# The last stage of the gated-DeltaNet head moved into the next head, in a hybrid decoder layer on one core

### Which function is being tuned?

```python
h = rmsnorm(x, norm1_w)
proj = h @ w_in
qkv, new_buf = causal_conv(concat([qg, kg, vg]), conv_buf, conv_w)
s_gdn, og = gdn_chunked(q, k, v, beta, g, s_gdn, chunk)
s_hg,  oh = hgrn2_chunked(qh, kh, vh, gh, s_hg, chunk)
def gated_head_norm(o, z, w):
    y = o * lax.rsqrt(jnp.mean(o * o, axis=-1, keepdims=True) + EPS)
    return y * w.astype(jnp.float32) * jax.nn.silu(z.astype(jnp.float32))
mix = concat([gated_head_norm(og, zg, gdn_norm_w), gated_head_norm(oh, zh, hg_norm_w)])
x = x + mix @ w_out
u = jax.nn.relu(rmsnorm(x, norm2_w) @ w_up)
x = x + (u * u) @ w_down
```

### What does the change do?

The GDN stage `out` (the sums over the head dimension for its norm on TensorE, logarithm and exponential on ScalarE, and the two products of the gated norm on VectorE) leaves position 61 of its own head and becomes the stage `gdn_out` at position 2 of the next head; for head 7 it opens the drain. The 32 GDN stages that were spread over positions 25 to 57 are spread over 25 to 63. Three HGRN2 stages move by one position (`gates` 0 to 3, `conv_in` 5 to 6, `gates_b` 8 to 9). ScalarE's two waits for evacuations in `gates` become one. In the drain the first split belongs to `gdn_out`, and the second stays with `gates`.

```diff
--- before.py
+++ after.py
@@ -68,7 +68,7 @@
 MIX_GROUPS = [(0, 4), (4, 7), (8, 12), (12, 15)]
 UB = [0, 1, 2, 4, 5, 6, 7]
 BLOCK_AT = [2, 3, 0, 1, 4, 5]
-SPLITS = {"gates": (0,), "gates_b": (2,), "turn_v": (3,), "turn_k": (4,), "stw": (5,), "diag": (6,), "l1": (7,), "l2": (8,),
+SPLITS = {"gdn_out": (0,), "gates_b": (2,), "turn_v": (3,), "turn_k": (4,), "stw": (5,), "diag": (6,), "l1": (7,), "l2": (8,),
           "l4": (9,), "l16": (10,), "l32": (11,), "l64": (12,), "o": (13, 14), "out": (15,)}
 F_ORDER = ([f"{i}_{k}" for k in range(KP - 1) for i in range(3)]
            + ["0_7", "1_7", "3a", "2_7", "3b", "4", "5a", "5b", "6"])
@@ -172,9 +172,8 @@
 T_STEPS = [f"{s}{b}" for b in INV[:-1] for s in ("p", "tp", "t")]
 GDN_STAGES = {"gates": 0, "norms": 14, "rows": 15, "scores": 20, "turn_v": 21, "turn_k": 22, "ws0": 23, "turn_r0": 24,
               **spread(["t1"] + T_STEPS + ["p64", "tp64", "vn0", "st0"]
-                       + [f"{s}_{c}" for c in range(1, NW) for s in ("ws", "vn", "st")], 25, 57),
-              "out": 61}
-HG_STAGES = {"gates": 0, "conv_in": 5, "gates_b": 8, "turn_v": 10, "turn_k": 18, "stw": 20, "diag": 22,
+                       + [f"{s}_{c}" for c in range(1, NW) for s in ("ws", "vn", "st")], 25, 63)}
+HG_STAGES = {"gdn_out": 2, "gates": 3, "conv_in": 6, "gates_b": 9, "turn_v": 10, "turn_k": 18, "stw": 20, "diag": 22,
              **spread([f"l{b}" for b in LEVELS] + ["o", "out", "st0"], 24, 58)}
 
 START_PE = ["conv_rows", "vec_rows"] + [f"turn{k}" for k in range(KT)] + ["rstd", "cols"]
@@ -1092,7 +1091,9 @@
             def hg(stage, h, next_first):
 
                 W = lambda steps, name: steps.wait(pe, name, h)
-                if stage == "conv_in":
+                if stage == "gdn_out":
+                    gdn("out", h, False)
+                elif stage == "conv_in":
                     if next_first is not None:
                         conv_in(next_first, False)
                 elif stage in ("gates", "gates_b"):
@@ -1462,10 +1463,11 @@
             def hg(stage, h):
                 W = lambda steps, name: steps.wait(act, name, h)
                 done = hact.done
-                if stage == "gates":
-                    act.wait_ge(s_evac, h * 8 + 7)
+                if stage == "gdn_out":
+                    gdn("out", h, False)
+                elif stage == "gates":
+                    act.wait_ge(s_evac, h * 8 + 9)
                     done(A(hf[:, :], hf[:, :], ACT.Exp, scale=-1.0), "exp")
-                    act.wait_ge(s_evac, h * 8 + 9)
                     done(A(ho[:, :], hz[:, :], ACT.Exp, scale=-1.0), "zexp")
                     gdve.wait(act, "y", h)
                     W(hdve, "clamp")
@@ -1540,10 +1542,10 @@
             hi(OUT_U0 + 1, (OUT_U0 + 1) % RAW)
             for st in HG_STAGES:
                 hg(st, HEADS - 1)
+                if st == "gates":
+                    split_hi(1)
                 for n in SPLITS.get(st, ()):
                     split_hi(n)
-                if st == "gates":
-                    split_hi(1)
                 if st in ("l8", "l16"):
                     u_ = OUT_U0 + (2 if st == "l8" else 3)
                     hi(u_, u_ % RAW)
```

### What did one profiled run look like?

The page is one execution under the profiler, slowest core; times in us unless marked ns, Lnnn a source line. Parts: engine busy times, 40 slices in busy tenths (PEclk is TensorE's granted clock), DMA queues, the critical chain, the costliest instruction groups (busy, mean ns, idle before and its releaser), DMA issues.

```text
span 3076.0 us, 52468 instructions
## 1 busy us (share of the span) xinstructions
PE 2976.6 (97%) x22024; PEld 2922.0 (95%) x22024; DVE 2035.4 (66%) x2820; ACT 1204.5 (39%) x1522; POOL 320.2 (10%) x433
## 2 busy tenths in 40 slices
PE   7999999999999999978999999999998999999998
PEld 7999999999999999978999999999998999999998
DVE  5556464637374656454458777777778888878885
ACT  4333333333233333333344444444445444444454
POOL 5110101020111010101110000000000000000011
PEclk9999999999999999988999999999999999999999
DMA  7233464523232324234325444444548666666665
GB/s 211 57 80 67 75 67 54 87 59 86 52 83 60 77 61 82 60 112 136 108 83 156 140 150 148 143 157 137 162 145 270 192 197 191 197 196 194 187 200 186
DMA packets 513499, 392.61 MB, mean 128 GB/s; under 512 B 16400, under 2 KB 483040, under 8 KB 513264
## 3 DMA queue, kind: packets, MB, share of 16 engines
q1 hardware_dynamic: 461664, 268.86, 35.6%
q0 software_dynamic: 22832, 88.39, 7.9%
q10 hardware_dynamic: 28768, 32.00, 3.6%
HBM read 304.87 MB, written 84.33 MB: 127 GB/s over the span
## 4 chain that ended last, share of the span: by engine, by line
PE 85%; DVE 9%; ACT 3%; issue 2%; DMA 1%; POOL 0%; DVEq 0%; ACTq 0%; POOLq 0%
PE main L1228 39%; PE main L883 27%; PE mx L1228 6%; PE mx L1126 2%; DVE w_lo L1765 1%; PE mx L1027 1%; PE mx L1035 1%; PE mx L943 1%; PE mx L959 1%; DVE tmp L1873 1%; PE mx L986 1%; PE mx L1069 1%; PE mx L994 1%; PE mx L1133 0%; PE mx L1007 0%
## 5 line engine op out<-in xcount | busy, mean ns | idle before, releaser
L883 PE MATMUL main<-h_hi,w_hi 128*128 128x296 f32 (+1 forms) x2592 | 615.0, 319 | 19.0 <-DVE h_lo L2162 9.6
L1228 PE MATMUL main<-forms_a,w_hi 128*128 128x288 f32 x3072 | 618.7, 297 | 8.6 <-DVE forms_a L2340 4.7
L1228 PE MATMUL main<-forms_b,w_hi 128*128 128x288 f32 x3072 | 614.0, 295 | 6.9 <-DVE forms_b L2340 4.9
L883 PE MATMUL main<-h_lo,w_hi 128*128 128x296 f32 (+1 forms) x2592 | 569.4, 301 | 0.0
L883 PE MATMUL main<-h_hi,w_lo 128*128 128x296 f32 (+1 forms) x2592 | 568.3, 301 | 0.0
L1228 PEld LDWEIGHTS main<-forms_a,w_hi 128*128 128x128 f32 x3072 | 497.7, 190 | 9.5 <-issue 9.3
L1228 PEld LDWEIGHTS main<-forms_b,w_hi 128*128 128x128 f32 x3072 | 492.1, 188 | 8.3 <-issue 5.5
L1228 PE MATMUL main<-forms_a,w_lo 128*128 128x288 f32 x1536 | 456.6, 297 | 0.0
L1228 PE MATMUL main<-forms_b,w_lo 128*128 128x288 f32 x1536 | 452.2, 294 | 0.0
L883 PEld LDWEIGHTS main<-h_hi,w_hi 128*128 128x128 f32 x2592 | 419.7, 193 | 31.1 <-DVE w_lo L1765 10.2
L883 PEld LDWEIGHTS main<-h_lo,w_hi 128*128 128x128 f32 x2592 | 426.8, 191 | 0.0
(11 more groups left out here) (382 smaller groups left out, 3684.0 us busy)
## 6 DMA issues: line engine op xcount, KB each, us to landing
w_raw<-in_w_in SPq DMA_DIRECT2D x130, 512.0 KB, 8.2
w_raw<-in_w_up SPq DMA_DIRECT2D x128, 512.0 KB, 4.1
w_raw<-in_w_down SPq DMA_DIRECT2D x100, 512.0 KB, 4.4
u_forms<-ub POOLq DMA_DIRECT2D x32, 1152.0 KB, 6.7
z<-x_scratch SPq DMA_DIRECT2D x32, 576.0 KB, 7.6
x_scratch<-z POOLq DMA_DIRECT2D x31, 576.0 KB, 3.1
stage<-u_forms ACTq DMA_DIRECT2D x30, 576.0 KB, 4.0
w_raw<-in_w_out SPq DMA_DIRECT2D x32, 512.0 KB, 3.9
```

Of the source, the lines that this page charges most:

```text
L883: ins = mm(out[:, half, :], w[:, ring, k, :], x[:, kx, half * width:half * width + width], start=first and n == 0, stop=last_ and n == 2)
L1228: ins = mm(out, w[:, k, :], x[:, kx, :], start=i in (0, 1, 3) and k == 0 and n == 0, stop=k == KP - 1 and n == 2, skip_group_check=True)
```

### How fast was the old version?

| what | value |
|---|---|
| time, median of 3 runs | 3077.74 us (3073.07 to 3081.22) |
| the profiled execution's own time | 3077.74 us |
| span of the profile | 3076.0 us |
| TensorE (PE) busy | 2976.6 us (97%) |
| VectorE (DVE) busy | 2035.4 us (66%) |
| ScalarE (ACT) busy | 1204.5 us (39%) |
| GpSimd (POOL) busy | 320.2 us (10%) |
| mean granted TensorE clock | 0.984 |
| chain that ended last | PE 85%, DVE 9%, ACT 3% |

### What did the forecast say?

TensorE, streaming the input projection, was taken as the bound over eight heads. 22 us in seven heads, 0.8 us for the eighth's spacing and about 3 us of drain gave 25 us slower, 3102 us; predicted 3100 us, between 3085 and 3112.

### Faster or slower?

Slower: a run takes 0.69% more time than it did.

| | time, median | range | ratio to the kernel before, 95% interval |
|---|---|---|---|
| before | 3075.40 us | 3071.31 to 3081.22 | |
| the change | 3095.93 us | 3093.49 to 3100.50 | 1.0069 (1.005 to 1.009) |
| the change, in a second set of runs | 3095.01 us (before there 3071.25) | 3093.40 to 3101.73 | 1.0081 (1.0067 to 1.0094) |

The change made the kernel 20.5 us slower, and 23.8 us in the second set.

A forecast was written before the change was run, and what follows sets the result against it.

The forecast's parts named there:

- The main cause: At the HGRN2 state products: late norm sums lengthen TensorE's key-copy wait by about 2.4 us, 3.2 us a head, 22 us.
- The wider spacing: In each head's GDN stages: 0.9 us won at the residual, 1.7 us lost on VectorE, net cost 0.8 us a head.
- The drain: In the last head's HGRN2 part: the same late chain, with little to cover it, costs about 3 us.

### Why was the prediction right, and where its sum was not?

The prediction was 3100 us, within 3085 to 3112 us, and slower with a chance of 0.82. Measured were 3095.93 us against 3075.40 us before, so the outcome was as forecast. The change is slower because TensorE waits 16.7 us longer for VectorE's key copy at the HGRN2 state products, and because its clock fell behind some of these waits. Three terms of the forecast's sum missed, and they happened to offset each other.

**The main cause, named and sized rightly.** The forecast was that the sums for the GDN norm, now behind the next head's third k-slice, start VectorE's chain late, and that TensorE waits about 2.4 us a head longer for the key copy at the HGRN2 state products, 17 us in seven heads. The wait went from 5.4 to 22.1 us, 16.7 us more. In one turn the chain from the clamp to the key copy (VectorE's work between the clamp of the HGRN2 gates and the copy of the decayed keys) took 15.07 us, and 15.08 us before: only its start moved, and it did not take up the shift. When only the state products were placed three k-slices later in the changed kernel, the wait fell to 4.9 us and the time to 0.9994 (0.9985 to 1.0003) of the kernel before.

**The clock, left out.** The forecast priced a wait at its own length. The waits were 2.88 to 4.34 us long, and over the 10 us behind them the granted clock was 0.69 to 0.76 in four of seven turns (1.2 GHz for a part of them, 2.4 GHz for the rest), where PE did 58 to 63 matmuls instead of 80: 11.5 us lost in that execution. In a second profiled execution of the same kernel, with waits of 21.8 us in all, three of seven turns fell and 6.4 us were lost. Two changed kernels show that the standing still brings it. Eleven matmuls whose result nothing reads, put into each of the seven waits, won 10.9 us (3095.01 to 3084.10 us on one chip, ratios 1.0081 and 1.0042): in two executions the clock held in all twelve turns where 0.35 to 0.83 us of standing were left, and fell in both where 2.77 and 3.02 us were. And in the kernel before, a like wait made only by placing the state products earlier cost 29.4 us for 17.0 us of waiting, with the clock down behind all seven. The account of the change is then 16.7 us of wait at the state products, 6.4 us of wait won back, and 6 to 12 us of clock behind the wait, 17 to 22 us against 20.5 and 23.8 us measured. Another drop of the clock, behind the row broadcast (the GDN stage `rows`), took 13.6 us before and 20.4 and 13.6 us in the two executions of the change. With it the account closes for each of them, read against the profiled execution of the kernel before. The waits, the clock behind them and the other drop are 10.4 + 11.5 + 6.8 = 28.7 us in the first, which took 29.3 us longer (3107.0 - 3077.74), and 10.1 + 6.4 + 0 = 16.5 us in the second, which took 16.2 us longer (3093.90 - 3077.74). No run isolated that other drop, and it is not shown that the change has a part in it.

The Trainium skill has the mechanism in "TensorE: Matmul & The Clock Gate", section "What's actually happening": "the default state is throttled, and activity releases the throttle", with 1.2 and 2.4 GHz as the two levels. The trace agrees: a stretch of 1 us behind such a wait shows a granted clock of 0.50, one 5 us later 1.00, and matmuls put into the wait kept the clock up in six turns of seven. The same page of the Trainium skill, in its section "HAM oscillation — how this bites in real kernels", tells of a kernel that pays this anew at each recurring wait. Here it was not paid at every wait, but in four turns of seven in one execution and three in the other.

**The wider spacing, priced with the wrong sign.** The forecast was 0.9 us a head won and 1.7 us lost, since a masked copy, an evacuation and a weight subtraction would all run on VectorE ahead of the state's two updates. The win came: TensorE's wait of 6.4 us for the residual, which VectorE makes for the chunk product, is gone. The order came too: the masked copy began at 1177.45 us, the evacuation at 1178.73, the weight subtraction at 1179.41 and the two updates at 1180.54 and 1181.91. The price did not: the wait for the first state copy stayed at 0.7 us a head (4.8 and 4.9 us in all), because VectorE was still ready for the second update 0.15 us before TensorE's products for it were, where it had been 0.76 us early before. The forecast charged the added work and left out that VectorE had stood waiting there. With the moved stage but the old spacing the kernel took 3104.50 us, ratio 1.0107 (1.0092 to 1.0122), against 1.0069 and 1.0081 for the change: by these ratios, from different sets of runs, the spacing gave 8 to 12 us back, where a cost of 0.8 us a head had been forecast. The waits show 8.0 us of it, 6.4 at the residual and 1.6 at the state products (23.7 against 22.1 us).

**The drain, priced too high.** The drain is the HGRN2 part of the last head, which runs behind the eighth input projection. About 3 us were forecast for it. From the row broadcast of head 7 to the first product behind the drain's last long wait, the kernel before took 1416.42 - 1263.21 = 153.21 us and the change 1447.08 - 1293.62 = 153.46 us. The waits of PE in the change's drain, up to the state products:

```profile
1368.62 1.26 PE L942 MATMUL mx<-tmp,ones 128*128 128x296 f32 x4 [1.09 <-ACT tmp L1450]
1370.72 0.77 PE L958 MATMUL mx<-ident,hv 128*128 128x128 f32 x5 [0.84 <-ACT tmp L1453]
1374.80 0.53 PE L882 MATMUL main<-h_hi,w_hi 128*128 128x288 f32 x2 [3.31 <-DVE h_lo L2166]
1383.13 1.33 PE L958 MATMUL mx<-ident,tmp 128*128 128x128 f32 x5 [5.51 <-DVE tmp L2048]
1388.60 0.80 PE L1113 MATMUL mx<-tmp 128*128 128x128 f32 x2 [4.14 <-DVE tmp L2062]
```

And the two that stood there before, for the first split and at the state products:

```profile
1349.10 0.85 PE L883 MATMUL main<-h_hi,w_hi 128*128 128x288 f32 x2 [9.59 <-DVE h_lo L2162]
1356.93 0.80 PE L1112 MATMUL mx<-tmp 128*128 128x128 f32 x2 [4.17 <-DVE tmp L2058]
```

The first split is made sooner in the new order, so TensorE's long wait breaks into shorter ones, 14.9 us in place of 13.8 (9.59 + 4.17). The key copy came 1.3 us later against the row broadcast (1387.72 - 1293.62 = 94.10 us, before 1356.06 - 1263.21 = 92.85), not 3: the evacuation and the weight subtraction had been done while VectorE waited for the norm.

So the total was near partly by luck, because the misses had different signs: 1.7 us in each of eight heads and about 3 us in the drain, some 16 us, were too much, and the clock's 6 to 12 us were left out. The terms of the forecast also add up to 26 us rather than the 25 that it names, and its 3100 us lies a little below its own sum.

### What carries over to other kernels?

A stage moved out of the bounding engine's way moves everything that hangs on it: follow the chain from it to the next place where the bounding engine waits already. Here it waited 0.64 us there in most turns, so a later start of the chain was paid in full, less what the bounding engine itself came later. Where the wait had grown to 2.9 us, part of its price was the clock behind it: read the granted clock in a stretch behind each such wait too. Placing the consumer three k-slices later took the whole loss away (ratio 0.9994), so the positions of producer and consumer are worth moving together.

### What did the runs show of the hardware that was not expected?

- The same wait is not followed by the same clock. Waits of 2.88 and 2.89 us were followed by a granted clock of 0.69 to 0.70 three times and of 1.00 twice in one execution; in another of the same kernel, five waits of 2.89 and 2.90 us brought one drop, to 0.69. With the old spacing in place of the wider one, five waits of 2.87 to 2.88 us were each followed by 0.83. A longer wait did not settle it either: one of 3.34 us was followed by 1.00 in the first execution and by 0.83 in the second. This is a source of spread between executions: seven turns took 1172.66 us in the profiled execution of the change (120.96 to 1293.62) and 1160.22 us in the other (117.52 to 1277.74), with waits of 22.1 and 21.8 us at the state products and 5.1 us more of clock lost behind them in the first.
- A granted clock of 0.70 over such a stretch cost 2.8 us of time: from the state products to the next head's transposes, 888.10 to 943.67 us took 55.57 us with it, and 721.76 to 774.57 us took 52.81 us without it.
